# Expert weights of a mixture-of-experts stage: gate and up of a slot loaded whole instead of in two halves

## The edit

The gate and up matrices of a slot are loaded whole, in two transfers of 1 MB, after all gate and up matmuls of the step before. A semaphore now belongs to a slot and not to a half; TensorE waits for it ahead of the slot's matmul of k = 0, and the semaphore that reported the first half's matmuls is gone.

```diff
-        gu_loaded, down_loaded = [sem(f"gu_loaded{i}") for i in range(2)], sem("down_loaded")
-        gu_half_done = sem("gu_half_done")
+        gu_loaded, down_loaded = [sem(f"gu_loaded{i}") for i in range(COLS)], sem("down_loaded")
...
-            def gate_up(c, k_half, e, cond):
-
-                k = slice(KD // 2 * k_half, KD // 2 * k_half + KD // 2)
+            def gate_up(c, e, cond):
+
                 for g, w in enumerate((w_expert_gate, w_expert_up)):
-                    sp.dma_start(w_wide[c][:, g, k, :], w[0][bass.ds(e, 1)].rearrange("a (p k) f -> (a p) k f", k=KD)[:, k, :],
-                                 cond=cond).then_inc(gu_loaded[k_half], 16)
+                    sp.dma_start(w_wide[c][:, g, :, :], w[0][bass.ds(e, 1)].rearrange("a (p k) f -> (a p) k f", k=KD),
+                                 cond=cond).then_inc(gu_loaded[c], 16)
...
             for c in range(COLS):
                 first.append(sp.value_load(blk_exp[0:1, c:c + 1], min_val=0, max_val=N_EXP - 1))
-                gate_up(c, 0, first[c], None)
-            for c in range(COLS):
-                gate_up(c, 1, first[c], None)
+                gate_up(c, first[c], None)
...
-                    sp.wait_ge(gu_half_done, q)
-                    for c in range(COLS):
-                        gate_up(c, 0, e[c], new[c] > 0)
                     sp.wait_ge(gu_done, q)
                     for c in range(COLS):
-                        gate_up(c, 1, e[c], new[c] > 0)
+                        gate_up(c, e[c], new[c] > 0)
                     sp.wait_ge(down_done, 2 * q)
                     for c in range(COLS):
                         down(c, e[c], new[c] > 0)
...
-                for k_half in range(2):
-                    pe.wait_ge(gu_loaded[k_half], 32 * COLS * q + 32 * COLS)
-                    for k in range(KD // 2 * k_half, KD // 2 * k_half + KD // 2):
-                        for c in range(COLS):
-                            mm = pe.matmul(GU_BANK[s % 2][BLK * c:BLK * c + BLK, :], xgT[s % 2][:, k, BLK * c:BLK * c + BLK],
-                                           w_wide[c][:, :, k, :], start=(k == 0), stop=(k == KD - 1))
-                    mm.then_inc((gu_half_done, gu_done)[k_half], 1)
+                for k in range(KD):
+                    for c in range(COLS):
+                        if k == 0:
+                            pe.wait_ge(gu_loaded[c], 32 * q + 32)
+                        mm = pe.matmul(GU_BANK[s % 2][BLK * c:BLK * c + BLK, :], xgT[s % 2][:, k, BLK * c:BLK * c + BLK],
+                                       w_wide[c][:, :, k, :], start=(k == 0), stop=(k == KD - 1))
+                mm.then_inc(gu_done, 1)
```

## The program it belongs to

```python
    xs = t[row_tok].reshape(n_blocks, MOE_BLOCK, d)

    def expert_block(args):
        xb, e = args
        hid = jax.nn.silu(xb @ w_gate[e]) * (xb @ w_up[e])
        return hid @ w_down[e]

    ys = lax.map(expert_block, (xs, blk_e)).reshape(n_rows, d)
    out = jnp.zeros((n_tok, d), h.dtype).at[row_tok].add(ys * row_w[:, None].astype(h.dtype))
```

## Where the time went without the edit

| What | Value |
|---|---|
| Time, median of three runs | 1596.21 us |
| The profiled execution: its time, its span | 1596.57 us, 1594.8 us |
| PE busy over the span | 1359.2 us (85%) |
| Matmuls of gate and up (L1070), each 128x32 by 128x512 | 960 |
| PE idle ahead of them, most of it for a transfer | 81.9 us |
| PE idle ahead of the down matmuls (L1085) | 26.5 us |
| From 1300 to 1400 us: PE busy, DMA share, rate | 65.48 us, 1.01, 396 GB/s |
| From 1400 to 1500 us: PE busy, DMA share, rate | 68.28 us, 0.99, 382 GB/s |
| Issue to landing of a 1 MB transfer of w_in, median | 5.2 us |

### Its profile

One profiled execution on the slowest core, in us unless ns is written; L12 is line 12 of the kernel. 1 busy time (PEld: TensorE's weight loads), 2 busy tenths in 40 slices (PEclk: granted clock), 3 DMA queues, 4 the chain that ended last, 5 costly groups with the idle time before them and its releaser, 6 DMA issues.

```text
span 1594.8 us, 15118 instructions
## 1 busy us (share of the span) xinstructions
PE 1359.2 (85%) x5581; PEld 662.0 (42%) x5581; DVE 415.9 (26%) x849; ACT 307.5 (19%) x590; POOL 61.1 (4%) x116
## 2 busy tenths in 40 slices
PE   5999998988899999999999999999983657766671
PEld 2444544434445555545465555644552112222120
DVE  2013334334454774301101023111254000000004
ACT  2114122222363322102202031100210000000002
POOL 2000000000000000000000010000001011101110
PEclk9999999988999999999999999999995898989796
DMA  9123222123232112112112121322116999999994
GB/s 345 53 90 121 106 106 98 39 75 106 76 96 65 56 40 92 53 53 105 54 53 101 44 82 40 99 82 84 59 53 240 405 383 392 389 412 364 384 393 165
DMA packets 98198, 241.36 MB, mean 151 GB/s; under 512 B 8816, under 2 KB 34656, under 8 KB 93024
## 3 DMA queue, kind: packets, MB, share of 16 engines
q1 hardware_dynamic: 92080, 229.95, 39.2%
q0 software_dynamic: 5152, 8.50, 1.5%
q10 hardware_dynamic: 912, 2.16, 0.3%
HBM read 300.82 MB, written 12.11 MB: 196 GB/s over the span
## 4 chain that ended last, share of the span: by engine, by line
PE 72%; DMA 14%; DVE 5%; SPq 4%; ACT 3%; issue 2%; ACTq 0%; DVEq 0%; POOLq 0%; POOL 0%
PE proj_ps L740 20%; PE proj_ps L757 13%; PE proj_ps L737 12%; DMA branchT<-in_w_expert_up 7%; PE proj_ps L762 7%; DMA branchT<-in_w_expert_down 5%; PE bank L1019 3%; PE bank L1070 2%; SPq L504 2%; PE bank L1085 2%; DMA w_ring<-in_w_in 1%; PE bank L896 1%; PE bank L862 1%; PE proj_ps L656 1%; PE bank L966 1%
## 5 line engine op out<-in xcount | busy, mean ns | idle before, releaser
L740 PE MATMUL proj_ps<-hT,w_ring 128*128 128x512 f32 x736 | 325.3, 602 | 3.0 <-DMA w_ring<-in_w_in 3.0
L757 PE MATMUL proj_ps<-hT,w_ring 128*128 128x512 f32 x512 | 226.1, 594 | 2.0 <-ACT arena L1138 1.2
L740 PEld LDWEIGHTS proj_ps<-hT,w_ring 128*128 128x128 f32 x736 | 140.9, 193 | 179.9 <-issue 175.7
L1070 PE MATMUL bank<-w_ring,arena 128*32 128x512 f32 x480 | 139.6, 736 | 81.9 <-DMA branchT<-in_w_expert_up 80.7
L737 PE MATMUL proj_ps<-w_ring,hT 128*128 128x512 f32 x448 | 198.8, 603 | 5.3 <-DMA w_ring<-in_w_in 3.1
L757 PEld LDWEIGHTS proj_ps<-hT,w_ring 128*128 128x128 f32 x512 | 95.8, 190 | 117.4 <-issue 113.4
L737 PEld LDWEIGHTS proj_ps<-w_ring,hT 128*128 128x128 f32 x448 | 101.1, 227 | 100.5 <-issue 78.8
L1070 PE MATMUL bank<-hT,arena 128*32 128x512 f32 x240 | 139.3, 736 | 0.0
L1070 PE MATMUL bank<-branchT,arena 128*32 128x512 f32 x240 | 139.3, 735 | 0.0
L762 PE MATMUL proj_ps<-branchT,w_ring 128*128 128x512 f32 x256 | 115.1, 592 | 0.0
L1145 ACT ACTIVATE arena<-proj_ps 128x512 f32<-128x512 f32 x70 | 41.5, 593 | 353.9 <-PE proj_ps L740 221.7
(11 more groups left out here) (396 smaller groups left out, 1275.0 us busy)
## 6 DMA issues: line engine op xcount, KB each, us to landing
w_ring<-in_w_in SPq DMA_DIRECT2D x18, 2048.0 KB, 7.8
w_ring<-in_w_expert_gate SPq DMA_DIRECT2D x60, 512.0 KB
w_ring<-in_w_expert_up SPq DMA_DIRECT2D x60, 512.0 KB
arena<-in_w_expert_down SPq DMA_DIRECT2D x30, 1024.0 KB
branchT<-in_w_expert_down SPq DMA_DIRECT2D x30, 1024.0 KB
w_ring<-in_w_ada SPq DMA_DIRECT2D x10, 2048.0 KB, 9.5
w_ring<-in_w_in SPq DMA_DIRECT2D x16, 1024.0 KB, 5.2
hT<-in_w_expert_gate SPq DMA_DIRECT2D x30, 512.0 KB
```

What stands on the lines that cost most here:

```text
L740: mm = pe.matmul(ps[:], w[:, k, P * m:P * m + P], hT[:, k, :], start=(k == 0), stop=(k == KD - 1))
L757: mm = pe.matmul(proj_ps[0][:], g_slot[slot][:, k, c0:c0 + P], hT[:, k, :], start=(k == 0), stop=(k == KD - 1))
L1070: mm = pe.matmul(GU_BANK[s % 2][BLK * c:BLK * c + BLK, :], xgT[s % 2][:, k, BLK * c:BLK * c + BLK], w_wide[c][:, :, k, :], start=(k == 0), ...
```

## Timing with the edit

Run time went up by 3.8%.

The changed kernel takes 1655.43 us, the median of four runs (1654.79 to 1658.19), where the kernel before takes 1595.2 us (1593.66 to 1597.13). The ratio is 1.0381, with a 95% interval of 1.0364 to 1.0397: the change costs 60 us.

The account below looks back on a forecast made before the run. Transfers were taken to bound the expert stage; a cycle of 25.6 us against 22.0 us costs 3.6 us a step, 50 us over fourteen, plus 2 us for the last step: about 1648 us, range 1618 to 1676.

Parts of the forecast that it names:

- The stage is bound by its transfers: Expert stage: transfers bound the kernel, with slices at up to 419 GB/s and 124.49 MB passing in the stage.
- Both halves' matmuls in one burst take 9 us: Gate and up matmuls: half a step takes 5.38 us with a slow start; run together, both halves take 9 us.
- 0.3 us from the last matmul to the issue: Release of the next step's loads: SP issues 0.3 us after the last gate and up matmul.
- The cycle of 25.6 us: One expert step: 9 + 0.3 + 2.6 + 13.0 + 0.7 = 25.6 us, against 22.0 us before.
- The term for gathered rows: Expert step's cycle: 0.7 us added for gathered rows.
- 2.6 us for start and landing: Next step's first load: a lone 1 MB transfer lands 5.2 us after issue, 2.6 us more than at 410 GB/s.
- 2 us for a longer last step: End of the expert stage: the last step grows by 2 us, added to 50 us over fourteen steps.
- Eight issues less save nothing, as the queue is full when they come: Issue of gate and up loads: eight fewer issues save nothing, since the queue is full then.
- The strongest way to the other side, 8 KB rows move faster: Gate and up loads: 8 KB rows beat 4 KB; 5% off the bytes gives 10 us, 1586 us; chance of faster 0.05.
- a loss of 1 to 2 us a step: Forecasts for late start and late release, each alone: 1596 to 1620 us and 1600 to 1625 us.

## Looking back

### Why the prediction was right in time, and where its steps were not

The prediction was 1648 us, the measured time is 1655 us, slower as forecast. The main cause of the outcome is that the DMA queue, which bounds the expert stage, runs empty once a step: with gate and up loaded whole, the next step's loads are issued only after all gate and up matmuls, when the down matrices behind which those matmuls were to hide have already passed. The DMA engines stand still for 77 us of the stage in place of 7 us. What shows it: the same 1 MB transfers, with the four slots worked and released in pairs so that loads go on while matmuls run, took 1598.6 us beside 1594.9 us of the kernel before. The forecast had this mechanism, and its sum was built on it.

- **The stage is bound by its transfers.** Held for the stage as a whole: before the change the DMA share was 0.98 over it, with PE busy for 66%. The change added 59.9 us there, with the same bytes, and nothing outside.
- **Both halves' matmuls in one burst take 9 us.** Held: the fifteen bursts take 8.5 to 9.9 us, 9.1 us on average. That is less than two halves of 5.4 us, since PE starts from the lower clock once instead of twice: in one step of the changed kernel the granted clock is 0.50 as the burst begins, after idling, and 1.00 later in it, which are 1.2 and 2.4 GHz. The clock is still part of the price. Matmuls of a slot follow each other every 0.85 us at the lower level and every 0.43 us at the higher, and in the burst of that step six of the sixteen start at the lower: by an estimate from these, 2.5 us a step. Before, such time was hidden behind loads; now nothing hides it. No run changed the clock alone.
- **0.3 us from the last matmul to the issue.** Held: from 1326.1 to 1326.46 us in one step of the changed kernel.
- **The cycle of 25.6 us.** Mis-sized: 26.5 us from down matmuls to down matmuls. Burst and issue were right, so the 0.9 us lie in the load. The term for gathered rows was 0.7 us; that queue takes 5.3% of the 16 engines over 407 us in the changed kernel, 1.4 us a step, and it falls into the load time, because the queues move nothing in the last 2 us before an issue. Gate and up are 5.39 MB a step and not 5.33, as the first loads go out before the window from which the bytes were taken: 0.15 us more. Of the 2.6 us for start and landing, the start is some 1.8 us: in the first two stretches of 2 us after an issue the rate is 75 and 375 GB/s, the mean of the thirteen reloads after the first, against 410. The rest was not measured by itself.
- **2 us for a longer last step.** Wrong in sign: the first down matmuls come 2.3 us earlier than before, 1248.1 against 1250.4 us, and nothing is lost at the end. 14 x 4.44 us - 2.3 us = 60 us, against 50 + 2 us forecast. Here luck helped: 12 us too little in the cycles and 4 us too much at the ends partly cancel.
- **"Eight issues less save nothing, as the queue is full when they come."** This step failed, and it contradicts the rest of the forecast: in the changed kernel the queue is empty when they come. With the transfers cut back to 512 KB and all else as changed, the kernel took 1695.4 us. So the late release costs 100 us with 512 KB transfers, and 1 MB transfers with 8 KB rows give 40 us back. The time does not show the failure, because the sum was built for 1 MB transfers from the start.
- **The strongest way to the other side, 8 KB rows move faster.** In a full queue they hardly do: 512 KB transfers with 4 KB rows run at 411 GB/s in the kernel before and at 415 GB/s in the changed kernel with 512 KB transfers, 1 MB ones with 8 KB rows at 420 GB/s. After a gap the 512 KB form is slower, 227 against 321 GB/s over the first 6 us. But the rows are not what holds it down: 1 MB transfers with 4 KB rows, 1675.5 us, start later and are then at 418 GB/s from 4 us after the issue on, as the 8 KB rows are. The forecast had set this rival aside because two slices of the first load show 413 GB/s each; the two slices ahead of them, with 4 KB rows in 512 KB transfers, show 375 and 401 GB/s.
- **Expected of two experiments: a loss of 1 to 2 us a step.** Both were too low. TensorE waiting for both halves cost 48 us, and issuing both halves' loads late cost 43 us, each alone in the kernel before, 3.4 and 3.1 us a step. First, the gap is longer than counted: the down matrices were to last 6.5 us after the landing, but with the late issue the rate is 344 GB/s from 1.8 to 3.8 us after it and 143 GB/s in the 2 us behind that. With the late start the matmuls ahead of the issue also took longer, so that it came 6.9 us after the landing where 5.3 us had been counted. Second, both kernels come back at 212 to 218 GB/s for 6 us. How the miss divides between the two was not measured.

The Trainium skill, in DMA: Bandwidth & Descriptors, section Rules for kernel authors, asks for 128 partitions and at least 1 MiB per DMA for the highest bandwidth, and advises to issue a DMA early and wait late. This case agrees with the second: issued early, pair by pair, the same transfers took 1598.6 us, and issued late 1655.4 us. For the first, 512 KB transfers over 128 partitions reach 411 to 415 GB/s against 420 GB/s while the queue stays full; in these runs size shows only when it has run dry.

### What to carry to other kernels

With one buffer per operand, what counts is the moment at which the next load is issued, set against the landing of the last one: as long as it comes while other bytes are still queued, transfers of 512 KB cost nothing here; a few microseconds later, each step pays a gap, and with 512 KB transfers a slow return as well. Before making transfers larger, ask what is released later by it. If larger ones are wanted, cut the work along the other axis (here slots in place of k), so that each transfer still belongs to a part of the work that can be released early.

### What the runs showed of the hardware that was not expected

How a queue that has run empty returns depends on its transfers. In stretches of 2 us from the first issue, as the mean of the thirteen reloads after the first, the rate is 75, 375 and 419 GB/s with 1 MB transfers of 8 KB rows, and 26, 298 and 419 GB/s with 1 MB of 4 KB rows: a start, and then the full rate. With 512 KB transfers of 4 KB rows it is 92, 244, 282, 359, 362 and 341 GB/s, so the low rate lasts for over 10 us. In one reload the DMA share is 0.93 and 0.94 where this form moves 256 and 299 GB/s: the engines count as busy and move fewer bytes. Against the changed kernel these six stretches are worth 2.1 us of the 2.9 us a step that the 512 KB form loses. The first load of the stage shows it too: in four stretches of 2 us from 1216 to 1224 us the kernel before, with 512 KB transfers, moves 401, 305, 389 and 354 GB/s, and the changed kernel with 1 MB transfers of 4 KB rows 414, 416, 406 and 414 GB/s. By what mechanism was not tried.

Transfers that cover only 64 partitions ran at half rate: 212 GB/s with a DMA share of 1.03, where 128 partitions give 410 to 420 GB/s, and the kernel took 1868 us. The Trainium skill advises in DMA: Bandwidth & Descriptors, section Rules for kernel authors, to use one transfer over 128 partitions in place of two over disjoint halves, as both use the same engines; this run agrees with the advice, and shows a price of 213 us for it.
